# Opening a two-layer encoder kernel: modulation factors by halves of the features, and the first projection steps begun on half of them

**Profile.** How to read it: one execution, slowest core, us unless ns; L and a number is a source line. 1 busy time by engine, 2 the same in 40 slices (tenths; PEclk the granted TensorE clock), 3 DMA queues, 4 the chain that set the end, 5 groups by cost and what they waited for, 6 DMA issues and landing times. The chain is left out here.

```text
span 2949.0 us, 61051 instructions
## 1 busy us (share of the span) xinstructions
PE 2824.0 (96%) x24967; PEld 2635.0 (89%) x24967; DVE 1719.6 (58%) x3113; ACT 1000.6 (34%) x2113; POOL 1531.6 (52%) x1382
## 2 busy tenths in 40 slices
PE   7999999997799999999999999999999999999998
PEld 5869999665699999999999999866699999999998
DVE  6489999556648533436797300066638534346785
ACT  3331211456425333333232211266525333333232
POOL 2222233664524777776575333144334777776675
PEclk8999999997999999999999999999999999999999
DMA  6736762833241222124322222263211221214322
GB/s 223 231 138 243 246 233 78 235 121 120 77 153 51 74 80 87 67 86 139 114 74 74 74 101 100 75 209 107 89 66 41 84 82 71 88 69 135 124 70 70
DMA packets 192389, 339.12 MB, mean 115 GB/s; under 512 B 27992, under 2 KB 107632, under 8 KB 190256
## 3 DMA queue, kind: packets, MB, share of 16 engines
q1 hardware_dynamic: 138832, 266.50, 26.9%
q10 hardware_dynamic: 53280, 68.72, 6.8%
HBM read 268.30 MB, written 79.49 MB: 118 GB/s over the span
## 5 line engine op out<-in xcount | busy, mean ns | idle before, releaser
L758 POOL TENSOR_TENSOR ah_ring_lo<-ah_raw,ah_ring_hi 128x512 fp32r<-128x512 f32 (+2 forms) x426 | 579.2, 1367 | 237.2 <-ACT ah_ring_hi L1182 146.6
L109 PE MATMUL tr_acc<-tr_quad_hi,ah_ring_hi 128*128 128x264 f32 x2432 | 693.5, 285 | 7.7 <-ACT tr_kept L1193 2.6
L111 PE MATMUL tr_acc<-tr_quad_hi,ah_ring_lo 128*128 128x264 f32 x2432 | 692.0, 285 | 0.0
L110 PE MATMUL tr_acc<-tr_quad_lo,ah_ring_hi 128*128 128x264 f32 x2432 | 689.6, 284 | 0.0
L109 PEld LDWEIGHTS tr_acc<-tr_quad_hi,ah_ring_hi 128*128 128x128 f32 x2432 | 457.9, 188 | 9.4 <-ACT tr_kept L1193 3.0
L110 PEld LDWEIGHTS tr_acc<-tr_quad_lo,ah_ring_hi 128*128 128x128 f32 x2432 | 458.0, 188 | 0.1
L111 PEld LDWEIGHTS tr_acc<-tr_quad_hi,ah_ring_lo 128*128 128x128 f32 x2432 | 457.6, 188 | 0.0
L1827 DVE TENSOR_SCALAR_CACHE_REDUCE f_q<-score,choose_trial 128x384 bf16<-128x384 f32 (+6 forms) x224 | 242.2, 1145 | 1.1
L3068 DVE CUSTOM_DVE_ANT_0 pc_prob<-pc_dots,pc_bias 128x640 f32<-128x640 f32 (+4 forms) x128 | 79.0, 654 | 273.8 <-POOL pc_bias L2871 251.9
L2151 POOL CAST f_w_hi<-f_raw 128x512 fp32r<-128x512 f32 x66 | 45.4, 688 | 354.3 <-DMA f_raw<-in_w_dram 235.3
L756 POOL CAST ah_ring_hi<-ah_raw 128x512 fp32r<-128x512 f32 (+1 forms) x114 | 72.1, 633 | 276.2 <-PE tr_acc L111 255.7
(11 more groups left out here) (426 smaller groups left out, 7333.9 us busy)
## 6 DMA issues: line engine op xcount, KB each, us to landing
f_ada_w<-in_w_ada_dram SPq DMA_DIRECT2D x48, 1024.0 KB, 7.4
scratch_inner<-tr_kept ACTq DMA_DIRECT2D x88, 264.0 KB, 2.3
ah_raw<-in_w_gate_dram SPq DMA_DIRECT2D x44, 512.0 KB, 3.5
ah_raw<-in_w_up_dram SPq DMA_DIRECT2D x44, 512.0 KB, 4.4
ah_raw<-in_w_down_dram SPq DMA_DIRECT2D x64, 256.0 KB, 3.2
f_raw<-in_w_dram SPq DMA_DIRECT2D x24, 512.0 KB, 9.6
out_z_dram<-f_stage ACTq DMA_DIRECT2D x60, 176.0 KB, 1.9
out_z_dram<-tr_value ACTq DMA_DIRECT2D x48, 176.0 KB, 2.0
```

What stands on the lines that cost most here:

```text
L109: pe.matmul(out, w_hi, hi, start=start, stop=False, skip_group_check=onto)
L110: pe.matmul(out, w_hi, lo, start=False, stop=False, skip_group_check=onto)
L111: return pe.matmul(out, w_lo, hi, start=False, stop=stop, skip_group_check=onto)
L758: pool.tensor_tensor(lo[:, 0:width], own, hi[:, 0:width].bitcast(F32), ALU.subtract).then_inc(w_ready, 1)
```

**Starting point.**

| | us |
|---|---|
| median of 3 executions | 2952.14 |
| lowest, highest | 2950.73, 2956.02 |
| profiled execution, its own time | 2950.88 |
| span of its core in the profile | 2949.0 |
| TensorE busy in the span (96%) | 2824.0 |
| VectorE busy in the span (58%) | 1719.6 |
| ScalarE busy in the span (34%) | 1000.6 |
| GpSimd busy in the span (52%) | 1531.6 |

**Computes.**

```python
def _rmsnorm(x, g):
    xf = x.astype(F32)
    y = xf * lax.rsqrt(jnp.mean(xf * xf, axis=-1, keepdims=True) + EPS)
    return (y * g.astype(F32)).astype(x.dtype)

def _adaln(c, w_ada, b_ada):
    mod = jnp.einsum('bd,de->be', jax.nn.silu(c), w_ada) + b_ada
    return jnp.split(mod, 6, axis=-1)

def _modulate(x, g, shift, scale):
    return _rmsnorm(x, g) * (1 + scale[:, None]) + shift[:, None]

# layer 0, the first lines
sh1p, sc1p, g1p, sh2p, sc2p, g2p = _adaln(c_prompt, w_ada[l], b_ada[l])
hp = _modulate(xp, norm_mix[l], sh1p, sc1p)
z = jnp.einsum('btd,de->bte', h, w_in)      # in the mixer of layer 0
```

**Patch.** The groups of factors are computed in the order shift k 0 to 3, scale k 0 to 3, shift k 4 to 7, scale k 4 to 7, and the gains are formed for each half of the features. The tiles are modulated in the order of `H_ORDER`: k 0 to 3 of all three thirds, then k 4 to 7 of all three. The multiplication by the inverse root ahead of the factors (`units_of`) is gone; every tile now takes the form that only the last third had, with the root and the gain in one operation and the shift in the next. The first six steps all belong to the first weight pair, and the second pair's weights are loaded behind all eight halves of the modulation weights. TensorE takes the first half of steps 0 and 1, then the third group of factors, the first half of step 2, the fourth group, and then the second halves. The five pieces of a bias line (`t5_line_of`) move behind the sums of squares and the first group.

```diff
+ADA_ORDER = [0, 2, 1, 3] + list(range(ADA_FIRST, ADA_GROUPS))
+H_ORDER = [(t, KD // 2 * half + k) for half in range(2) for t in range(3) for k in range(KD // 2)]
+H_NO = {at: n for n, at in enumerate(H_ORDER)}
...
-        self.steps = [(u, "z", a, t) for t in range(3) for u in range(2) for a in range(2)]
+        self.steps = [(0, "z", a, t) for t in range(3) for a in range(2)]
...
-            for n in range(3):
+            for n in range(2):
                 ada_weights(n)
             weights(0)
-            for n in range(3, 5):
+            for n in range(2, 2 * ADA_FIRST):
                 ada_weights(n)
             weights(1)
-            for n in range(5, 2 * ADA_FIRST):
-                ada_weights(n)
...
+            def first_steps(of, half):
+                for k in range(KD // 2 * half, KD // 2 * half + KD // 2):
+                    for s in of:
+                        u, kind, a, t = steps[s]
                         lo, hi = THIRDS[t]
+                        pe.wait_ge(h_ready, H_NO[t, k] + 1)
                         done = passes(pe, acc[s][:, 0:THIRD], blocks_view(w[u].hi)[:, a, k, :], blocks_view(w[u].lo)[:, a, k, :],
                                       moving.hi[:, k, lo:hi], moving.lo[:, k, lo:hi], k == 0, k == KD - 1)
...
+            square_sums(0)
+            square_sums(1)
+            square_sums(2)
+            ada_item("half0", 0)
+            ada_item("half1", 0)
+            for n in range(len(pieces)):
+                t5_line_of(n)
+            ada_item("half0", 1)
+            ada_item("turn", 0)
+            ada_item("half1", 1)
+            ada_item("turn", 1)
+            pe.wait_ge(w_ready, 1)
+            pe.wait_ge(root, 3)
+            first_steps((0, 1), 0)
+            ada_item("half0", 2)
+            ada_item("half1", 2)
+            ada_item("turn", 2)
+            first_steps((2,), 0)
+            ada_item("half0", 3)
+            ada_item("half1", 3)
+            ada_item("turn", 3)
+            first_steps((0, 1), 1)
+            first_steps((2,), 1)
...
+            upper_halves(0, range(KD // 2))
+            ada_item("half1", 2)
+            ada_item("turn", 2)
+            upper_halves(1, range(KD // 2))
+            upper_halves(2, range(2))
+            ada_item("half1", 3)
+            ada_item("turn", 3)
+            upper_halves(2, range(2, KD // 2))
+            upper_halves(0, range(KD // 2, KD))
+            upper_halves(1, range(KD // 2, KD))
             act.wait_ge(lines_stored, 64)
...
+            for n, (t, k) in enumerate(H_ORDER):
+                if t == 0 and k % (KD // 2) == 0:
+                    if n:
+                        lower_half(n - 1)
+                    gains(k // (KD // 2))
+                for lo, hi, of in THIRD_SPANS[t]:
+                    done = dve.scalar_tensor_tensor(out=x_of(k)[:, lo:hi], in0=x_of(k)[:, lo:hi], scalar=gain[:, k, of:of + 1],
+                                                    in1=rstd[:, lo:hi], op0=ALU.mult, op1=ALU.mult)
+                done.then_inc(modulated, 1)
+                if k % (KD // 2) or t:
+                    lower_half(n - 1)
+            lower_half(len(H_ORDER) - 1)
```

More of the change, by code:

```diff
@@ L1905, in __init__ @@
         self.units = units[:7] + [("tok", 2), ("tok", 3)] + units[7:] + [("tok", 0), ("tok", 1)]
-        self.steps = [(u, "z", a, t) for t in range(3) for u in range(2) for a in range(2)]
+        self.steps = [(0, "z", a, t) for t in range(3) for a in range(2)]
         for u, (kind, what) in enumerate(self.units):
-            if u < 2:
+            if u < 1:
                 continue
@@ L1988, in front_phase @@
         squares = [m.sem(f"f_squares{a}") for a in range(2)]
-        summed, root, inverse, unit_ready, gain_step = (m.sem(f"f_{x}") for x in ("summed", "root", "inverse", "unit", "gain"))
+        summed, root, inverse, gain_step = (m.sem(f"f_{x}") for x in ("summed", "root", "inverse", "gain"))
         modulated, h_hi, h_ready = (m.sem(f"f_{x}") for x in ("modulated", "h_hi", "h_ready"))
@@ L2058, in ada_weights @@
                     sp.wait_ge(ada_half, n - 5)
-                sp.dma_start(ada_w[ada_place(n)][:], io["w_ada"][g][:, :, KD // 2 * half:KD // 2 * half + KD // 2]).then_inc(ada_in[ada_place(n)], 16)
+                sp.dma_start(ada_w[ada_place(n)][:], io["w_ada"][ADA_ORDER[g]][:, :, KD // 2 * half:KD // 2 * half + KD // 2]).then_inc(ada_in[ada_place(n)], 16)
             def x_third(t):
@@ L2188, in ada_item @@
                         pe.wait_ge(pick_set, 4)
-                        pe.wait_ge(t5_scaled, len(pieces))
                     else:
@@ L2202, in ada_item @@
                     elif g < ADA_FIRST:
-                        if g == 1:
-                            pe.wait_ge(t5_scaled, len(pieces))
-                        else:
+                        if g > 1:
                             pe.wait_ge(ada_copied, g - 1)
@@ L2230, in t5_line_of @@
                     pe.wait_ge(tables_in, 48)
-                elif n == 4:
-                    pe.wait_ge(t5_scaled, 2)
-                pe.matmul(dots[n // 2 % 2][0:HA, n % 2, 0:hi - lo], t5, onehot[:, lo:hi], start=True, stop=True
+                elif n >= 2:
+                    pe.wait_ge(t5_scaled, n - 1)
+                pe.matmul(dots[0][0:HA, n % 2, 0:hi - lo], t5, onehot[:, lo:hi], start=True, stop=True
                           ).then_inc(t5_ready, 1)
@@ L2269, in first_steps @@
                             done.then_inc(step_done, 1)
-            first_steps()
+            square_sums(0)
[21 more added lines that the diff above has]
+            first_steps((2,), 1)
             for s, (u, kind, a, t) in enumerate(steps):
@@ L2289, in _ @@
                 for k in range(KD) if s not in fold_no else ():
-                    if s in (4, 8):
-                        pe.wait_ge(h_ready, KD * t + k + 1)
+                    if s == 4:
+                        pe.wait_ge(h_ready, H_NO[t, k] + 1)
                     if kind == "tok":
@@ L2340, in ada_item @@
                     for j in range(ADA_GROUP):
-                        at = g * ADA_GROUP + j
+                        at = ADA_ORDER[g] * ADA_GROUP + j
                         done = act.activation(modf[:, at, :], turn_bank(g)[:, 2 * j:2 * j + 2], ACT.Identity,
@@ L2401, in upper_halves @@
             def upper_halves(t, tiles):
-                lo, hi = THIRDS[t]
                 for k in tiles:
[L2404 to L2411, removed]
+                    act.wait_ge(modulated, H_NO[t, k] + 1)
+                    for lo, hi, of in THIRD_SPANS[t]:
+                        done = act.activation(moving.hi[:, k, lo:hi], x_of(k)[:, lo:hi], ACT.Identity,
+                                              bias=c.mod[:, 0, 0, k, of:of + 1])
+                    done.then_inc(h_hi, 1)
             act.dma_start(c.silu_c[:], io["cT"]).then_inc(c_in, 16)
@@ L2423, in t5_scale @@
                 act.wait_ge(t5_ready, n + 1)
-                act.activation(t5_line[n][:, 0:hi - lo], dots[n // 2 % 2][0:HA, n % 2, 0:hi - lo], ACT.Copy, scale=DH ** 0.5
+                act.activation(t5_line[n][:, 0:hi - lo], dots[0][0:HA, n % 2, 0:hi - lo], ACT.Copy, scale=DH ** 0.5
                                ).then_inc(t5_scaled, 1)
@@ L2434, in _ @@
             even_squares(1)
-            t5_scale(0)
-            t5_scale(1)
             even_squares(2)
@@ L2439, in _ @@
             roots(1)
-            t5_scale(2)
-            t5_scale(3)
             roots(2)
[L2443 to L2446, removed]
+            ada_item("half1", 0)
+            for n in range(len(pieces)):
+                t5_scale(n)
+            ada_item("turn", 0)
+            ada_item("half1", 1)
+            ada_item("turn", 1)
+            upper_halves(0, range(KD // 2))
[8 more added lines that the diff above has]
+            upper_halves(1, range(KD // 2, KD))
             act.wait_ge(lines_stored, 64)
-            upper_halves(0, range(KD))
-            upper_halves(1, range(4))
             for s in range(len(steps)):
-                if s in (1, 2):
-                    upper_halves(1, (s + 3,))
+                if s == 2:
+                    upper_halves(2, (4, 5))
                 elif s == 3:
-                    upper_halves(1, (6, 7))
-                elif s == 4:
-                    upper_halves(2, range(KD))
+                    upper_halves(2, (6, 7))
                 if s == plan.index_from:
@@ L2484, in inverse_roots @@
                 dve.reciprocal(rstd[:, lo:hi], rstd[:, lo:hi]).then_inc(inverse, 1)
[L2486 to L2490, removed]
             odd_squares(0)
@@ L2495, in _ @@
             inverse_roots(0)
-            units_of(0)
             inverse_roots(1)
-            units_of(1)
-            dve.wait_ge(ada_added, ADA_FIRST)
+            inverse_roots(2)
+            gain, shift = c.gains[:, 0], c.mod[:, 0, 0]
             dve.wait_ge(norms_in, 16)
[L2501 to L2535, removed]
+            def gains(half):
```

(15 more changed lines are left out.)

**Predicted.** The end of the six opening steps, about 78.7 us, was to bind; tiles, waits and three last steps put it at 77.5 to 79. Saving 1 us, perhaps 0.5 more, gave 2950.5 us, between 2944.5 and 2957.0.

**Outcome.** About level: a run takes 0.25% more time than it did.

The changed kernel takes 2959.89 us (median of 13 executions) against 2951.68 us for the kernel before: a ratio of 1.0025, with a 95% interval of 1.0018 to 1.0032. By the medians it is 8.2 us slower (a ratio of 1.0028, within that interval). Its profiled execution took 2959.89 us with a span of 2958.1 us.

What follows compares the result with a forecast made beforehand.

Steps and rivals of the forecast that it cites:

- the moment of the second gains: Opening, gains of the features' second half: about 57.5 us, from start at 37, 13 us of tiles, 7 to 8 waiting.
- The bound: End of the six opening steps, about 78.7 us before, is what has to move; everything behind is dense and shifts along.
- The half microsecond counted for the next weight pair: Next weight pair: perhaps 0.5 us saved, as its buffer comes free four steps earlier.
- The first half of the factors: Opening: needs only what is now consumed by about 34.12 + 1.08, so modulation starts at about 37 instead of 51.
- VectorE's idle time: Between the tiles: ScalarE twice stands behind a factor group TensorE takes after a half step; 7 to 8 us of idle.
- VectorE's own work: All 24 tiles in two-operation form: about 1.3 us each in the last third, 1.0 for others, together 26 us.
- The last three steps: Steps 3, 4 and 5 remain after second third's tiles at about 66, last at 71: 11.4 us, ending about 77.5.
- The clock: End of the six steps: 79 instead of 77.5 where half-filled stretches keep the clock at the level of 50 to 60.
- The other side: TensorE-ScalarE waits prove short, VectorE runs through, six steps end at 71, time 2944.5; chance 0.27 of over 0.2% faster.

**Why the prediction was wrong.**

I had predicted 2950.5 us, no change that counts, with a range up to 2957.0; the kernel took 2959.89.

The main cause of the loss is the late second half of the factors. The gains of the second half of the features are formed at 65.59 us, where the kernel before had all its gains at 50.57. The two groups of factors that they need stand in order behind other work on TensorE: the third behind the first half of steps 0 and 1 (42.87 to 48.91), the fourth behind the half of step 2, whose tiles VectorE itself delivers late. ScalarE waits for these groups, and VectorE waits 6.73 and 3.05 us for ScalarE. So TensorE's unbroken stretch starts at 67.87 instead of 52.74, 15.1 us later, with 36 of the 144 matmuls of the first six steps done, and those 36 are worth only 36 x 0.159 = 5.7 us at the full clock. With the third group multiplied ahead of the first half step, and nothing else changed, VectorE's first wait shrank from 6.73 to 0.72 us, and the time fell from 2959.89 to 2953.82 us: 6.1 of the 8.2 us are this order.

The step that failed is the moment of the second gains. The prediction had them at about 57.5 (start at 37, 13 us of tiles, 7 to 8 us of waiting), and they came 8 us later. From there on its sum holds, by an estimate from these rows: 108 matmuls at 0.159 us are 17.2 us, so a start of TensorE 8 us earlier, near 60, would have ended the six steps at the forecast 77.5 to 79 instead of about 87.

Point by point:

- *The bound.* The end of the first six steps was named as the moment that counts, with everything behind it shifting along. That holds: ScalarE empties the twelfth step 8.5 us later, and the time is 8.2 us longer. The half microsecond counted for the next weight pair doesn't show: its splitting does begin earlier (87.28 instead of 94.01), but TensorE was busy without a break from 80 to 100 in the kernel before too.
- *The first half of the factors.* Modulation of the tiles was to start at about 37; its first tile starts at 40.89. Between the first two groups the five pieces of the bias line take 4.15 us of TensorE, and the second group's matmuls take 1.94 us a half instead of 1.08. Little of this error counted: with the bias line put back between the sums of squares the first gains came 1.9 us earlier, at 38.61, the second ones only 0.5 us earlier, at 65.06, and the kernel still took 2959.0 us.
- *VectorE's idle time: the term that was mis-sized.* I put 7 to 8 us on the two waits behind factor groups; they were 9.8 us. A further 1.5 us were missing from the sum altogether: GpSimd's splitting of the second weight pair into upper and lower parts, which the change loads last, now falls from 47.50 to 55.6, beside the tiles, and three VectorE operations take 3.0 us for 1.5. With the later start this gives 3.9 + 2.3 + 1.5 = 7.7 us, nearly the whole distance from 57.5 to 65.59. The three terms account for the distance, but they aren't independent: an earlier start is eaten by a longer wait and a longer collision, as the run with the bias line shows.
- *VectorE's own work* was right: 0.99 us from tile to tile against my 1.0, 1.25 against 1.3.
- *The last three steps.* I let them hang on the second third's tiles, done at 66, and those were done at 74.9. But what bound there was TensorE's own rest of 108 matmuls. Its matmuls follow one another 0.16 us apart from 71.23, and it is busy for 9.95 of the 10 us from 70 to 80. The step order agrees: with two weight pairs put back in the changed kernel, so that four steps share each third, the twelfth step moved by 0.24 us and the time stayed at 2958.53, though there step 2 also waited for the second pair's weights. In the kernel before, the one-pair order alone costs 3.4 us (2955.26), because there TensorE does keep up with the tiles and then waits for them. A cost that binds in one kernel is covered in the other.
- *The clock.* The 1.5 us that I allowed for a low clock behind half-filled stretches were right in size for this execution: from 67.87 to 71.23 TensorE does 11 matmuls in 3.4 us, where the full clock's spacing gives 1.7. On this stretch it isn't what made the kernel slower, since the kernel before pays more on its own start (52.74 to 58.7: 20 matmuls in 6.0 us, for 3.2). But the low clock lies inside the late gains as well: the 24 matmuls ahead of the third group take 6.0 us for 3.8, and the fourth group's take 2.70 us where the third's take 1.95. By an estimate from these rows that is some 3 us on the way to the second gains; no run isolates it.
- *The other side.* I named a faster way as the strongest objection and held waits in series to be settled at 7 to 8 us; a slower end by a few us more of them is what came, and it had a chance of 0.15.

Taking both groups ahead of the first half step gave back less (2955.24) than taking one (2953.82). The two times have overlapping intervals, but the traces show a reason: with both, ScalarE takes the fourth group ahead of the second third's tiles too, and VectorE waits 3.18 us for it instead of 0.72. With the third group ahead, the fourth directly behind the first half step and two pairs again the kernel takes 2952.5 us, the time of the kernel before within some 3 us: there the halves cost nothing measurable, and win nothing either. How the last 2 us divide between the step order, the fourth group and the clock stays open. What the splitting costs by itself was read from the traces only; no run took it away.

**What to carry to other kernels.**

Beginning early on half of the data helps only if the other half isn't delayed by it: on engines that work in order, put the producers of the next half ahead of the first consumer, as soon as their data land. Price an early start by the moment from which the busiest engine runs without a break, and by how much work lies before it, not by the first instruction. And when a load is moved, follow what its arrival sets off on the other engines.

**What the runs showed of the hardware.**

VectorE and GpSimd slowed each other, which the prediction had left out. VectorE's scalar_tensor_tensor of 128x352 takes 0.58 us alone and mostly 0.93 to 1.62 us beside GpSimd's cast and subtraction of the weights; a pair of 128x320 and 128x32 goes from 0.70 to 2.08 us; GpSimd's cast goes from 0.61 to 0.91 us and its subtraction from 1.27 to 1.55. The Trainium skill, "SBUF — State Buffer", section "Who interferes with whom", says that a VectorE instruction with two inputs in SBUF contends with a GpSimd instruction that reads SBUF, and calls such contention an exclusive lock. These traces agree, though no run took GpSimd's operations away: both inputs lie in SBUF, and the longest VectorE operation, 1.62 us, exceeds its 0.58 by 1.04 us, less than one GpSimd subtraction of 1.27.

TensorE's early start was at the low clock, and it didn't keep the high one. From 42.87 to about 47.1 the changed kernel's matmuls were 0.29 us apart, then 0.16; from 56.5, after a stretch in which TensorE had waited for tiles, they were 0.29 us apart again, and once more from 67.87 to about 71. The windows show the granted clock at 0.64, 0.71, 0.67 and 0.94 from 40 to 80, between its two levels of 1.2 and 2.4 GHz.
